# An own-token block and decode gates in a hybrid decoder layer: the projection's first heavy weight piece taken as split products throughout

**Profiler page.** One profiled execution on the slowest core, in us unless ns is written; L12 is line 12 of the kernel. 1 busy time (PEld: TensorE's weight loads), 2 busy tenths in 40 slices (PEclk: granted clock), 3 DMA queues, 4 the chain that ended last, 5 costly groups with the idle time before them and its releaser, 6 DMA issues.

```text
span 498.3 us, 9282 instructions; the slowest of 8 cores (495.4 to 498.3 us)
## 1 busy us (share of the span) xinstructions
PE 489.0 (98%) x4014; PEld 475.6 (95%) x4014; DVE 200.7 (40%) x492; ACT 113.9 (23%) x238; POOL 54.8 (11%) x62
## 2 busy tenths in 40 slices
PE   7999999999999999999999999999999999999995
PEld 7999999999999998889999989999999999999995
DVE  1696545736574361403324085553321111110154
ACT  1442420313232421203121145310111111000033
POOL 3022332000332555000000000000000000000000
PEclk9999999999999999999999999999999999999999
DMA  7996635422442432221304089457999988999841
GB/s 223 321 339 240 239 100 197 170 85 107 169 109 69 143 128 105 85 84 41 130 2 169 1 267 333 173 179 249 283 303 290 303 289 295 280 307 287 291 112 44
DMA packets 16925, 93.92 MB, mean 188 GB/s; under 512 B 3060, under 2 KB 4212, under 8 KB 6772
## 3 DMA queue, kind: packets, MB, share of 16 engines
q1 hardware_dynamic: 15172, 87.81, 53.4%
q0 software_dynamic: 1280, 4.20, 2.8%
q10 hardware_dynamic: 432, 1.31, 1.0%
HBM read 91.72 MB, written 1.60 MB: 187 GB/s over the span
## 4 chain that ended last, share of the span: by engine, by line
issue 64%; PE 18%; DMA 6%; DVE 5%; POOLq 4%; POOL 1%; ACT 1%; DVEq 0%; ACTq 0%
PE acc L565 8%; PE pre L543 8%; DMA place_a_sb<-cache_k,page_rows_sb 3%; DMA place_h_sb<-x_own 2%; POOLq L449 2%; POOLq L452 2%; DMA place_a_sb<-cache_v,page_rows_sb 1%; DVE w_lo_sb L1126 1%; POOL place_a_sb L448 1%; DVE sq_sum_pre_sb L1082 1%; DVE place_s_sb L1326 1%; DVE dec_part_sb L1138 1%; PE m L572 0%; DVE place_g_sb L1102 0%; PE m L613 0%
## 5 line engine op out<-in xcount | busy, mean ns | idle before, releaser
L543 PE MATMUL pre<-w_hi_sb,x_hi_sb 128*128 128x256 f32 (+1 forms) x376 | 107.7, 286 | 0.0
L543 PE MATMUL pre<-w_lo_sb,x_hi_sb 128*128 128x256 f32 (+1 forms) x376 | 105.9, 282 | 0.0
L543 PE MATMUL pre<-w_hi_sb,x_lo_sb 128*128 128x256 f32 (+1 forms) x376 | 105.9, 282 | 0.0
L565 PE MATMUL acc<-place_n_sb,w_sb 128*128 128x129 f32 (+1 forms) x768 | 91.3, 278 | 2.1 <-DVE place_n_sb L1087 2.1
L565 PEld LDWEIGHTS acc<-place_n_sb,w_sb 128*128 128x128 f32 x768 | 89.2, 194 | 3.1 <-DMA w_sb<-w_pieces 2.3
L543 PEld LDWEIGHTS pre<-w_hi_sb,x_lo_sb 128*128 128x128 f32 x376 | 71.2, 189 | 0.0
L543 PEld LDWEIGHTS pre<-w_hi_sb,x_hi_sb 128*128 128x128 f32 x376 | 70.9, 189 | 0.0
L543 PEld LDWEIGHTS pre<-w_lo_sb,x_hi_sb 128*128 128x128 f32 x376 | 70.9, 189 | 0.0
L565 PE MATMUL acc<-place_a_sb,w_sb 128*128 128x129 f32 x352 | 40.1, 274 | 0.0
L565 PEld LDWEIGHTS acc<-place_a_sb,w_sb 128*128 128x128 f32 x352 | 39.7, 191 | 0.0
L1126 DVE TENSOR_TENSOR w_lo_sb<-w_sb,w_hi_sb 128x512 fp32r<-128x512 f32 x32 | 23.4, 794 | 28.1 <-ACT w_hi_sb L893 27.8
(11 more groups left out here) (312 smaller groups left out, 586.6 us busy)
## 6 DMA issues: line engine op xcount, KB each, us to landing
w_sb<-w_pieces SPq DMA_DIRECT2D x51, 1024.0 KB, 5.8
w_wide_sb<-w_pieces SPq DMA_DIRECT2D x25, 1024.0 KB, 6.2
place_g_sb<-x_pre SPq DMA_DIRECT2D x4, 512.0 KB, 10.3
place_v_sb<-w_pieces SPq DMA_DIRECT2D x2, 1024.0 KB, 19.5
w_sb<-w_pieces ACTq DMA_DIRECT2D x1, 1024.0 KB, 10.2
place_k_sb<-x_pre SPq DMA_DIRECT2D x2, 512.0 KB, 13.3
place_h_sb<-x_own SPq DMA_DIRECT2D x1, 568.0 KB, 10.0
x_spare_sb<-x_pre SPq DMA_DIRECT2D x1, 512.0 KB, 21.4
```

Source lines behind the costliest of these rows:

```text
L543: mm = nc.tensor.matmul(pre[:, n % 2, 0:2 * c].rearrange("p (b c) -> p b c", b=2), xp[:, j, k, :], wp[:, k:k + KD + 1:KD, 0:c], start=(k = ...
L565: mm = nc.tensor.matmul(acc[:, g % ACC, b * n:(b + 1) * n], weights(p)[:, tile, :], x, start=(starts and t == 0), stop=(ends and t == len( ...
```

**Starting point.**

- median of 3 runs (lowest to highest): 565.95 us (500.06 to 577.72)
- the profiled execution: 500.01 us
- its span, slowest core (all cores): 498.3 us (495.4 to 498.3)
- TensorE busy, whole span: 489.0 us (98%)
- VectorE, ScalarE, GpSimd busy: 200.7, 113.9, 54.8 us
- TensorE's wait for VectorE's first normed tile (L1087): 2.1 us
- VectorE weighing a heavy piece by the decode token (L1138), mean of one of 8: 589 ns
- last small matmuls for gates (L626): 0.31 us

**Task.**

```python
xn = rmsnorm(h, g_mix)
proj = xn @ w_in
(mq, mk, mv, mo, mi, mf, cb, cc, cx, sq, sk, sv, gates) = jnp.split(proj, split_points, axis=-1)
i_pre = (mi + b_if[:M_HEADS]).astype(f32)
log_f = jax.nn.log_sigmoid((mf + b_if[M_HEADS:]).astype(f32))
hm, C, n, m = mlstm_chunkwise(mq, mk, mv, i_pre, log_f, C0, n0, m0)   # reshaped to 4 heads of 128
xc = cc * cx
conv = sum(conv_w[j] * full[:, j:j + T] for j in range(CONV_K))
```

**Modification.** The own tokens are normalised and split first, and become the first of eight blocks of mv 0; `number_of` gives the own block number 0. The plain mv 0 piece, the `w_if` matmuls and the transposes that followed are gone. The decode token's part of mv 0 is weighed on VectorE and turned by TensorE as for the other heavy pieces; its gates are a product and a reduce on VectorE and one small matmul. The pieces mo 0 and mv 0 change places, the window's loads come later, and the order of all four engines' lists changes up to the end of the first heavy piece.

```diff
-WINDOW_AFTER = (1, 3, 4, 6, 7, 8, 9)
+WINDOW_AFTER = (3, 6, 7, 8, 9, 10, 11)
-ORDER = [("mq", 0), ("mq", 1), HEAVY_PIECES[0], ("mo", 0), ("mo", 1)] + BETWEEN + [("cb", 1), ("g", 0)]
+ORDER = [("mq", 0), ("mq", 1), ("mo", 0), HEAVY_PIECES[0], ("mo", 1)] + BETWEEN + [("cb", 1), ("g", 0)]
...
+        def number_of(kind, i, j):
+            return WINDOW[kind, i] + (j if (kind, i) != HEAVY_PIECES[0] else (j + 1) % BLOCKS)
...
# TensorE (piece's new argument sums puts pre_sums between its two halves)
                 def first_window(j):
-                    if j == 0:
+                    if j == NPRE:
                         pe.wait_ge(sem("if_split"), 1)
-                    pe.wait_ge(sem("x_split"), j + 1)
+                        pe.wait_ge(sem("own_split"), 1)
+                    else:
+                        pe.wait_ge(sem("x_split"), j + 1)
                     window_block("mv", 0, j)
 
                 piece("mq", 1)
-                pre_sums(0)
-                piece("mv", 0)
                 piece("mo", 0)
+                first_window(NPRE)
+                piece("mo", 1, sums=0)
+                piece("cx", 0)
+                piece("cx", 1)
                 first_window(0)
                 pre_sums(1)
-                piece("mo", 1)
-                piece("cx", 0)
-                pre_sums(2)
+                piece("cc", 0)
+                piece("cc", 1, sums=2)
                 first_window(1)
-                piece("cx", 1)
-                pre_sums(3)
-                piece("cc", 0)
+                pe.wait_ge(sem("dec_if_ready"), 1)
+                nc.tensor.matmul(m0[:, 384:384 + 2 * H], ones[:, :], dec_if_sum[:, :], start=True, stop=True).then_inc(sem("dec_spread"), 1)
+                turn_dec("mv", 0, m0)
+                piece("sq", 0, sums=3)
                 first_window(2)
                 pre_sums(4)
-                piece("cc", 1)
+                piece("sq", 1)
                 first_window(3)
                 pre_sums(5)
-                pe.wait_ge(sem("w_if_in"), 16)
-                for k in range(KD):
-                    mm = nc.tensor.matmul(m0[0:2 * H, 0:NT], w_if[:, k, :], xn[:, k, OWN], start=(k == 0), stop=(k == KD - 1))
-                mm.then_inc(sem("if_ready"), 1)
-                piece("sq", 0)
                 first_window(4)
                 pre_sums(6)
-                pe.wait_ge(sem("if_rows_ready"), 1)
-                pe.wait_ge(sem("consts"), 1)
-                for j, m in ((0, P), (1, 1)):
-                    mm = nc.tensor.matmul(m0[0:m, 256 + j * 2 * H:256 + (j + 1) * 2 * H], if_rows[:, j * P:j * P + m], ident[0:2 * H, 0:2 * H], start=True, stop=True)
-                mm.then_inc(sem("if_by_token"), 1)
-                piece("sq", 1)
+                piece("cb", 0)
                 first_window(5)
-                pe.wait_ge(sem("raw_ready"), 1)
-                nc.tensor.matmul(m0[:, 384:384 + 2 * H], ones[0:1, :], raw_dec[:, :], start=True, stop=True).then_inc(sem("dec_spread"), 1)
-                piece("cb", 0)
                 first_window(6)
                 piece("cb", 1)
                 piece("g", 0)
...
-                for n in range(2):
-                    mm = nc.tensor.transpose(by_head(m2)[:, n, :], own["mv"][:, n, 0:P], ident[:, :])
-                mm.then_inc(sem("v_turned"), 1)
...
# ScalarE
+                sc.wait_ge(sem("own_normed"), 1)
+                nc.scalar.activation(x_hi[:, NPRE], own_normed[:, :, :], ACT.Copy).then_inc(sem("own_rounded"), 1)
+                round_weights(0)
                 square_window(0)
+                take_block("mv", 0, NPRE)
                 rms_window(0)
-                round_weights(0)
                 round_window(0)
                 square_window(1)
-                square_window(2)
                 take_block("mv", 0, 0)
                 rms_window(1)
+                square_window(2)
                 round_window(1)
                 square_window(3)
                 rms_window(2)
                 round_window(2)
+                take_block("mv", 0, 1)
                 square_window(4)
...
+                rms_window(3)
+                round_window(3)
+                square_window(5)
+                take_block("mv", 0, 2)
+                rms_window(4)
+                round_window(4)
+                square_window(6)
+                take_block("mv", 0, 3)
+                rms_window(5)
+                round_window(5)
+                take_block("mv", 0, 4)
+                rms_window(6)
+                round_window(6)
...
# VectorE
+                nc.vector.tensor_tensor(own_normed[:, :, :], xn[:, :, HALO:HALO + P], rstd[:, HALO:HALO + P].unsqueeze(1).to_broadcast([P, KD, P]),
+                                        ALU.mult).then_inc(sem("own_normed"), 1)
...
+                take("mo", 1)
+                weigh_dec("mv", 0, 0)
+                take_factor(0)
+                weigh_dec("mv", 0, 1)
+                nc.vector.tensor_tensor(dec_if[:, :, :], w_if[:, :, :], x_dec[:, :].unsqueeze(2).to_broadcast([P, KD, 2 * H]), ALU.mult)
+                dve.drain()
+                nc.vector.tensor_reduce(dec_if_sum[:, :], dec_if[:, :, :].rearrange("p k c -> p c k"), AX.X, ALU.add).then_inc(sem("dec_if_ready"), 1)
                 sum_window(1)
...
                 sum_window(3)
                 take_if(1)
-                take_factor(1)
                 sum_window(4)
                 normalise(3)
-                dve.wait_ge(acc_read, GROUP["cx", 1] + 1)
-                take_conv_in(0)
+                take("sq", 0)
                 sum_window(5)
                 take_if(2)
                 normalise(4)
-                take_conv_in(1)
                 sum_window(6)
+                take_dec("mv", 0, own["mv"][:, 0:2, DEC], m0)
+                take("sq", 1)
                 take_if(3)
                 normalise(5)
...
                 take_if(4)
                 normalise(6)
```

More of the change, by code:

```diff
@@ L109, in groups_of @@
     return [([[(b * KD + k, k) for k in range(KD)] for b in range(2)], True, True)]
-WITH_WINDOW = HEAVY_PIECES[1:]
 BLOCKS = NPRE + 1
@@ L118 @@
 for _key in ORDER:
-    if _key in WITH_WINDOW:
+    if _key in HEAVY_PIECES:
         continue
@@ L127 @@
     WINDOW[_key] = _n
-    _n += 4 if _key[0] == "sk" else NPRE if _key == HEAVY_PIECES[0] else BLOCKS
+    _n += 4 if _key[0] == "sk" else BLOCKS
     WINDOW_END.append(_n)
@@ L210, in split_layer @@
         w = sb("w", [P, RING, TILES, P])
-        if_rows = place_s[0:2 * H, 0:NT]
+        dec_if = sb("dec_if", [P, KD, 2 * H])
+        dec_if_sum = sb("dec_if_sum", [P, 2 * H])
         place_k = sb("place_k", [P, H * T])
@@ L237, in x_raw @@
             r = j % X_RING
-            if r == 2:
-                return x_spare[:, :, :]
-            place, at = (place_g, r) if r < 2 else (place_k, r - 1)
+            place, at = (place_g, r) if r < 2 else (place_a, 0) if r == 2 else (place_k, r - 1)
             return place[:, at * KD * P:(at + 1) * KD * P].rearrange("p (k t) -> p k t", k=KD)
@@ L249, in split_layer @@
         raw = sb("if_raw", [P, NPRE + 2, 2 * H])
-        raw_dec = sb("if_raw_dec", [1, 2 * H])
         f_abs = sb("f_abs", [P, NPRE + 2, H])
@@ L280, in split_layer @@
         z_dec, z_abs, soft, later = (sb(n, [P, PAGES, H]) for n in ("z_dec", "z_abs", "soft", "later"))
-        with nc.sbuf_tensor("under_x_hi_sb", [P, NPRE, KD, P], F32), nc.sbuf_tensor("x_spare_sb", [P, KD, P], F32) as x_spare, \
+        with nc.sbuf_tensor("under_x_hi_sb", [P, BLOCKS, KD, P], F32), \
                 nc.sbuf_tensor("under_x_lo_sb", [P, NPRE, KD, P], F32), nc.sbuf_tensor("x_own_normed_sb", [P, KD, P], F32) as own_normed:
@@ L349, in load @@
                         sp.wait_ge(*used(before(p)))
[L350 to L353, removed]
+                        if ORDER[before(p)] in HEAVY_PIECES:
+                            sp.wait_ge(sem("dec_weighed"), HEAVY_PIECES.index(ORDER[before(p)]) + 1)
                     sp.dma_start(weights(p), io["w_pieces"][p].rearrange("p (t n) -> p t n", t=TILES)).then_inc(w_landed[SLOT[p]], 16)
@@ L376, in _ @@
                         sp.dma_start(io["conv_old"], par("conv_state")).then_inc(sem("stored"), 16)
-                sp.wait_ge(sem("dec_taken"), len(WITH_WINDOW))
+                sp.wait_ge(sem("dec_taken"), len(HEAVY_PIECES))
                 sp.wait_ge(pre_read, WINDOW_END[-1])
@@ L427, in _ @@
                 pool.wait_ge(acc_ready, GROUP["mo", 1] + 1)
+                pool.wait_ge(sem("dec_weighed"), 1)
                 nc.gpsimd.memset(mv_tok[:, :, :, P:V1], 1.0)
@@ L494, in turn_dec @@
                     heavy = HEAVY_PIECES.index((kind, i))
-                    pe.wait_ge(sem("dec_weighed"), heavy)
-                    if heavy > 1:
-                        pe.wait_ge(sem("dec_taken"), heavy - 1)
+                    pe.wait_ge(sem("dec_weighed"), heavy + 1)
+                    if heavy:
+                        pe.wait_ge(sem("dec_taken"), heavy)
                     for b in range(2):
```

(90 more changed lines are left out.)

**Predicted.** TensorE was taken to bound the stage: about 3.5 us less on its list against 4 to 6 us of new relay waits, net 1 us slower, 501.0 us against the profiled 500.01 us; range 495.5 to 574.0 us.

**Effect.** Change in run time: +0.43%.

The changed kernel takes 502.47 us (median of 15 executions), the kernel before 500.77 us over as many. The ratio of the two is 1.0043, with a 95% interval of 1.0028 to 1.0058; it is taken over undisturbed executions alone, as in some others the cores of a die ran at a lower clock, among them two of the three behind the median of 565.95 us shown further up. The change thus costs some 2.2 us (0.0043 times 500.77): small, but clear of noise.

A forecast was written before the change was run, and what follows sets the result against it.

The forecast's parts named there:

- The mechanism at block 4: First heavy piece: block 3 ends near 65.7 us, block 4's tokens are ready near 69 us, TensorE waits 3 us.
- blocks 5 and 6: Later window blocks of the first heavy piece: each finds its inputs late by 1 to 1.5 us.
- The net: Whole kernel: less TensorE work against new relay waits leaves it 1 us slower, within 2%.
- Two short waits for sums early on: Early on TensorE: two waits for sums, 0.5 us together, should go.
- The work taken off TensorE: TensorE's list: plain mv piece 3.60 us, gate matmuls 1.86, turning 0.43 and smaller ones removed; own block 2.94 added.
- 4 to 6 us of new waits: TensorE at window blocks 4 to 6: estimated new waits for the relay, with an error of 3 us.
- the relay keeps up, 496.5 us: Strongest opposite case: no wait opens on TensorE and the whole 3.5 us saving shows; no separate chance given.
- within 2%, slightly slower: Whole kernel: net 1 us slower; chance of staying within 2% 0.92, of over 2% either way 0.04 each.
- The range up to 574 us: Whole kernel: 495.5 to 574.0 us, set wide because earlier runs with the same lists spread from 500.06 to 577.72 us.
- VectorE is overloaded by the decode token's weighings: VectorE: it gets 8 weighings of 0.59 us just when the relay starts; no chance given.
- a light piece is missing between blocks 3 and 4: TensorE's later blocks are crowded, as block 4 follows block 3 without a light piece between; no chance given.

**Why the prediction was right and wrong.**

**The main cause.** The changed kernel is 0.43% slower because TensorE, which is the bottleneck, waits for window blocks whose split tokens come late: 3.4 us of new waits on one core, 2.8 of them ahead of block 4. They are late by the order of the lists: VectorE summed the squares of block 5 before it read block 2's gates, ScalarE copied block 2 and took block 4's rstd only after that, and so block 4 was normalised at 62.75 us. With only these two list entries exchanged, on VectorE and on ScalarE, normalising began at 60.31 us and the kernel took 0.9984 of the time before (0.9970 to 0.9997), 0.6% less than as changed. The order itself is not new: the kernel before has it too, and there block 4's tokens were ready at 59.70 us and wanted at 63.54 us. What the change did is to use up this slack, as the relay as a whole starts later: the low part of block 0 is ready 23.6 us after TensorE's first projection matmul, before it was 14.7 us; for block 6 it is 69.7 against 62.6 us (medians of 8 cores). The exchange shows that the order makes the loss in the changed kernel; that the late start used up the slack is read from the rows, and no run put the start back.

**The mechanism at block 4 was foreseen.** The prediction followed the lists by hand: block 3 ends near 65.7 us, block 4's tokens are ready near 69 us, a wait of 3 us, because of block 5's squares and sum. The trace has 68.43 us and 2.8 us. It said further that blocks 5 and 6 would be late by 1 to 1.5 us each: on core 1, whose clock stayed full, they were late by 0.9 and 1.0 us.

**The net was mis-sized: 1 us was said, about 2.2 us measured, and the step that failed is the early waits.** By terms:
- "Two short waits for sums early on, 0.5 us together, should go too." They did not go; the early waits grew. Between its first projection matmul and 45 us TensorE waited 0.6 us in the kernel before and 1.4 us in the changed one (medians of 8 cores). So a term put at 0.5 us less came out at 0.8 us more, and these 1.3 us are about the whole difference between 1 and 2.2 us. Of the new waits 0.6 us are for the sums of block 1; with only 2 of the 8 weighings of the decode token left on VectorE they were gone. The others are 0.2 to 1.3 us for the split weights ahead of the own block on seven cores, and 1.1 us for the weights of mo 1 to land on core 0; no run took these apart.
- The work taken off TensorE was sized about right. The trace of the kernel before gives 6.2 us removed (the plain piece 3.60, the gate matmuls 1.86, their turning 0.43, the last small ones 0.31), less 2.94 us for the own block and 0.4 us for the decode token added, 2.9 us in this stage. On core 0 the stage grew by 3.2 us (77.13 to 80.35), while its waits grew by 4.2 us (0.9 to 5.1) and block 4 took 1.5 us longer at the low clock; what is left is 2.5 us less work.
- "4 to 6 us of new waits" for blocks 4 to 6. Core 1 had 4.7 us at full clock. Core 0 had 3.4 us, and 1.5 us of block 4 at a lower clock in the place of the rest, 4.9 us together.
- The clock was left out of the prediction, and that did little harm here. On core 0 block 4 took 4.6 us instead of 3.0, as the granted clock was 0.79 from 70 to 75 us, and so block 5 found its tokens ready. But cores 0 and 1 took the same 22.29 us from block 4 to the end of the stage. Only one core, at 22.88 us, lost anything. That it came out nearly even was luck: the argument had not considered it.

**The branch "the relay keeps up, 496.5 us" was not reached by any run.** Its premise failed, as the relay came 7 to 9 us later. The exchange of two entries comes nearest: 0.9984 of the time before, 0.8 us less, with 1.9 us of waits for blocks 5 and 6 left; without those it would be some 2.7 us less, an estimate from these two numbers, against the 3.5 us of the branch. What the branch overlooked is that a late relay holds TensorE in two ways. With blocks 4 to 6 made independent of the late deliveries, but the relay as late as ever, TensorE ran into VectorE's list, which holds the relay's last normalising ahead of the convolution and the gates: a new wait of 1.8 us ahead of the log_f matmuls, and the kernel still took 1.0016 of the time before (1.0000 to 1.0031).

**The number and the range.** 501.0 us was put on the scale of the profiled execution, 500.01 us. Read against the 565.95 us that stood as the median of before, it says a gain of 11.5%, which nothing in the argument supports; the forecast that the argument carries is "within 2%, slightly slower". The direction was right, the size under half of what was measured. The range up to 574 us answered for the spread of the three executions and not for the change: it says nothing about the effect.

**Rivals that fell.** That VectorE is overloaded by the decode token's weighings: with 2 of 8 left, the 2.8 us wait stayed and the kernel was at 1.0020 (1.0004 to 1.0036). That a light piece is missing between blocks 3 and 4: with one put there, a single wait of 4.1 us came ahead of block 5, ratio 1.0048 (1.0028 to 1.0068). That the low clock after the wait is a cost of its own: with the wait filled by idle matmuls, the clock stayed at 1.00 and the time did not fall (1.0052, 1.0037 to 1.0066). That TensorE's own list became dearer: with the waits for blocks 4 to 6 taken out the stage was 2.5 us shorter than in the changed kernel, and the terms above give less work, not more.

Open: the waits of 1.0 us each for blocks 5 and 6 that remain with the exchanged entries. Their cause was read from the lists (block 5 is normalised after block 3's copy), not tested; nor were the new waits for split weights and for weights to land, nor why the relay starts later.

**What to carry to other kernels.**

In a kernel of hand-ordered lists, work taken off the bottleneck engine is worth only what the chain that feeds it can deliver earlier: write down for each block when its input is ready and when it is wanted, before and after, and look at the first one whose slack turns negative. Then look for an entry of a later block standing ahead of an earlier one's in a feeder's list; two exchanged entries were worth 3 us here, more than the 2.2 us that the change cost. Price the waits ahead of the crowded place too; here they were what the forecast had wrong. And ask by which other engine the same late chain reaches the bottleneck.

**What the runs showed of the hardware.**

- **A short idle stretch of TensorE often lowers its granted clock afterwards, not on every core, and whether that costs time depends on what comes next.** After 2.8 us of waiting (65.7 to 68.5 us on core 0) the clock was 0.79 from 70 to 75 us; it fell on seven of the eight cores and stayed at 1.00 on core 1. After 4.1 us it fell on all eight, on core 0 to 0.50 from 75 to 80 us, 1.2 of 2.4 GHz, with 16 matmuls started in 3.56 busy us. After the 1.8 us wait ahead of log_f it fell on five, on core 0 to 0.50 from 90 to 92 us, and stayed at 1.00 on three; the five took 410.3 to 411.4 us for the rest of the kernel, the three 409.0 to 409.5 us. Waits of 1.0 us left it at 1.00 on all. Behind the wait for block 4 the loss vanished into the next waits on all cores but one. The Trainium skill, page "TensorE: Matmul & The Clock Gate", Part 1, says that the default state is throttled and that activity releases the throttle; the trace agrees, with the clock back at 1.00 from 75 us on, after TensorE had been busy for all 5.00 us from 70 to 75 us.
- **GpSimd blocks VectorE for a whole instruction.** In the changed kernel a multiply-add of VectorE took 2.40 us where its like takes 0.34, beside GpSimd's subtraction from 78.14 to 80.52 us:

```profile
78.26 2.40 DVE L1227 SCALAR_TENSOR_TENSOR place_i_sb<-conv_in_sb,place_h_sb,place_i_sb 128x128 f32<-128x128 f32 x1
...
80.72 0.34 DVE L1227 SCALAR_TENSOR_TENSOR place_i_sb<-conv_in_sb,place_h_sb,place_i_sb 128x128 f32<-128x128 f32 x1
```

In the kernel before, four subtractions that split the first heavy weights took 4.65 us beside a GpSimd one, and 2.50 us in the changed kernel, where GpSimd had nothing to do yet; the one that GpSimd's met took 2.85 us where its like takes 0.68. The Trainium skill, page "SBUF — State Buffer", section "Who interferes with whom", says that a VectorE instruction with two SBUF inputs contends with a GpSimd instruction that reads SBUF, and that whoever comes first holds the shared pair for the whole instruction. Both cases agree: GpSimd's instruction had begun first, and VectorE's ended only behind it, by 0.14 us in the changed kernel and by 0.55 us in the kernel before. So the relay's last step, put on GpSimd to spare VectorE, takes VectorE's time all the same when the two meet; here that was 2 us on VectorE's list, which with the waits for blocks 4 to 6 taken out was what held TensorE.
